# Two modulation groups spread over key, value and attention steps, and a projection with one PSUM bank per column block

### What is the reference?

```python
def encoder_layer(x, c, ...):
    mod = (jax.nn.silu(c) @ w_ada + b_ada)[:, None, :]
    shift1, scale1, gate1, shift2, scale2, gate2 = jnp.split(mod, N_MOD, axis=-1)
    h = rmsnorm(x, g_attn) * (1 + scale1) + shift1
    u, q, k, v = jnp.split(h @ w_in, [...], axis=-1)
    q, k = rmsnorm(q.reshape(b, t, N_HEADS, HEAD_DIM), g_q), rmsnorm(k.reshape(...), g_k)
    f_out = fourier_mix(u, w_fmix)                 # 2-D DFT over positions and 128 channels, then a 128x128 map
    a_out = neighbourhood_attention(q, k, v, rpb)  # 8 heads of 64, window 8 x 16 on a 64-wide grid
    mix = jnp.concatenate([rmsnorm(f_out, g_fout), rmsnorm(a_out, g_aout)], axis=-1) @ w_o
    x = x + gate1 * mix
    h2 = rmsnorm(x, g_ffn) * (1 + scale2) + shift2
    return x + gate2 * ((jax.nn.silu(h2 @ w_gate) * (h2 @ w_up)) @ w_down)
```

### What does the change do?

Group 1 is now multiplied one tile behind each key and value step, group 2 one tile in attention steps 1 to 8. Each Fourier unit is cut in two halves over two steps; its map follows three steps after the unit began, and ScalarE and VectorE take the split of the map's result straight from PSUM. More weight splits stand in the attention steps, and GpSimd's four splits of projection weights go to VectorE. The attention half is scaled by the ratio of the two norms before the projection, so that both halves of a block add up in one PSUM bank, with eight banks for eight blocks; four Fourier halves are multiplied in attention steps 10 to 13.

```diff
 UNITS = UD + KT * FF // 8
-LO_BY_POOL = tuple(range(UU + FT, UO + 4)) + tuple(range(UG + 7, UD, 4))
+LO_BY_POOL = tuple(range(UG + 7, UD, 4))
...
         return n % RING
     if n < UG:
-        return (1, 2, 3, 4, 5, 6, 7, 0)[n - UO]
-    return (8, 9, 10, 1, 2, 3, 4, 5, 6, 7, 0)[(n - UG) % RING_FF]
+        return (1, 2, 3, 4, 5, 6, 8, 9)[n - UO]
+    return (7, 0, 10, 1, 2, 3, 4, 5, 6, 8, 9)[(n - UG) % RING_FF]
...
     if n < UU:
         return max(n + 4, UV[0] + 4)
-    if n < UG:
-        return (21, 22, 23, 24, 25, 26, 27, 28)[n - UO]
     return min(n + 7, UNITS)
...
         K_BANK = (6, 0, 2, 6)
-        Q_BANK = (6, 4, 6, 4)
+        Q_BANK = (6, 7, 6, 7)
         V_BANK = (0, 1, 2, 3, 5)
-        S_BANK, T_BANK, U_BANK, AV_BANK = (0, 1), (2, 3), 5, (6, 4)
-        F_BANK, MIX_SUM = (7, 5), (7, 6)
-        O_BANK, X1_SUM = (2, 0, 4), 6
-        G_BANK = (4, 2, 0, 6)
-        D_BANK = (0, 1, 6, 7, 4, 5, 2, 3)
-
-
-        ADA_STEP = {UK + j: (ADA_GROUP + 2 * j, ADA_GROUP + 2 * j + 1) for j in range(FT)}
-        ADA_STEP |= {UV[j]: (2 * ADA_GROUP + 2 * j, 2 * ADA_GROUP + 2 * j + 1) for j in range(FT)}
+        S_BANK, T_BANK, U_BANK, AV_BANK, F_BANK = (0, 1), (2, 3), 5, 6, 4
+        MIX_SUM = F_BANK, AV_BANK
+        O_BANK, X1_SUM = (5, 0, 7, 1, 2, 3, 4, 6), 5
+        G_BANK = (0, 2, 6, 4)
+        D_BANK = (6, 7, 4, 5, 0, 1, 2, 3)
+
+
+        ADA_STEP = {UK + j: ADA_GROUP + j for j in range(FT)} | {UV[j]: ADA_GROUP + FT + j for j in range(FT)}
+
+        ADA_WITH = {7: (12,), 8: (13,), 9: (14,), 11: (15,), 13: (16,), 15: (17,), 17: (18, 19), 18: (20, 21), 19: (22, 23)}
         def ada_load(a):
...
                     eng.tensor_copy(out, part).then_inc(done, 1)
+        SPLIT_O = {5: 28, 7: 29}
+
         DOWN_LATE, DOWN_AFTER = FF - 1, 36
         DOWN_TILES = [t for t in range(KT * FF) if t != DOWN_LATE]
...
         STEPS = 3 * FT
-        U_AT = {0: 0, 2: 1, 4: 2, 6: 3}
-        SPLIT_AT = {0: 15, 2: 17, 4: 18, 6: 20}
-        F_AT = {7: (0, 1), 8: (2, 3)}
+        U_AT = {2 * g + half: (g, half) for g in range(FT) for half in range(2)}
+        F_AT = {2 * g + 3: g for g in range(FT)}
+        ADA_TURN = {s: 2 * ADA_GROUP - 1 + s for s in range(1, 9)}
+        SPLIT_AT = {1: 15, 2: 16, 4: 17, 5: 18, 7: 19, 8: 20, 9: 21, 10: 22, 11: 23, 12: 24, 13: 25}
+        OUT_AT = {10: 0, 11: 1, 12: 2, 13: 3}
         with nc.Block() as block:
...
-                    after(sp, w_used, before_of(n) + 1 if before_of(n) >= 0 else UO if n >= UO else 0)
-                    if slots[slot_of(n)] in (ADA, ADA + 8192) and n < UG + RING_FF:
+                    if before_of(n) >= 0:
+                        sp.wait_ge(w_used, before_of(n) + 1)
+                    elif slot_of(n) in (8, 9):
                         sp.wait_ge(ada_used, ADA_UNITS)
-                    if slot_of(n) == RING_FF - 1 and n < UG + RING_FF:
+                    elif slot_of(n) == 10:
                         sp.wait_ge(mix_summed, 2)
+                    elif n >= UO:
+                        sp.wait_ge(w_used, UO)
                     sp.dma_start(w_raw[slot_of(n)][:], weights[n].rearrange("p (k m) -> p k m", m=128)
                                  ).then_inc(w_in[slot_of(n)], 16)
...
-                for a in ADA_STEP[UK + 1]:
+                for a in range(ADA_OWN, ADA_OWN + ADA_RING):
                     load_ada(a)
-                for n in range(UU):
-                    load_w(RING + n)
-                    if n in ADA_STEP and n > UK:
-                        for a in ADA_STEP[n]:
-                            if a + 2 < ADA_UNITS:
-                                load_ada(a + 2)
-                for n in range(RING + UU, UNITS):
+                for n in range(RING, UNITS):
                     load_w(n)
+                    for a in ADA_WITH.get(n, ()):
+                        load_ada(a)
                 for o in range(KT):
                     sp.wait_ge(y_ready, 2 * o + 2)
...
                 pool.dma_start(mk_p[:], mask_p).then_inc(bias_in, 16)
                 pool.dma_start(nb_s[:], bias_s).then_inc(bias_in, 16)
...
                         act.activation(maps[:], bank[:, MAPS_BANK:MAPS_BANK + 2], ACT.Copy).then_inc(maps_ready, 1)
                     else:
                         root_k(j - 1)
-                    if j == FT - 1:
-                        copy_mod(1)
                     hi_until(split_until(UK + j))
...
                     if j == FT - 1:
-                        copy_mod(2)
+                        copy_mod(1)
                     act.wait_ge(w_used, UQ[j] + 1)
...
                     act.wait_ge(mix_summed, half + 1)
-                    act.activation(r_mix[:, 1 - half], bank[:, MIX_SUM[half], 0:OWN], ACT.Sqrt, scale=1.0 / 512,
+                    act.activation(r_mix[:, half], bank[:, MIX_SUM[half], 0:OWN], ACT.Sqrt, scale=1.0 / 512,
                                    bias=eps_t[:]).then_inc(mix_rooted, 1)
-                def hi_mix(k):
-
-                    act.activation(mix_hl[:, k, 0], mix[:, k], ACT.Copy, scale=vec[:, V_GF + k:V_GF + k + 1]
-                                   ).then_inc(mix_hi_ready[k // FT], 1)
+                def take_u(g):
+                    act.wait_ge(w_used, UU + g + 1)
+                    act.activation(ut[:, g], bank[:, U_BANK, 0:2 * OWN].rearrange("p (c n) -> p c n", c=2), ACT.Copy
+                                   ).then_inc(u_ready, 1)
+
+                def hi_fourier_mix(g):
+                    act.wait_ge(f_summed, g + 1)
+                    part = bank[:, F_BANK, 0:OWN]
+                    act.activation(mix_hl[:, g, 0], part, ACT.Copy, scale=vec[:, V_GF + g:V_GF + g + 1]).then_inc(mix_hi_ready[0], 1)
+                    act.activation(sq_mix[:, g], part, ACT.Square).then_inc(f_squared, 1)
+
+                def hi_attention_mix(i):
+                    act.wait_ge(mix_normed, i + 1)
+                    act.activation(mix_hl[:, FT + i, 0], mix[:, FT + i], ACT.Copy).then_inc(mix_hi_ready[1], 1)
...
                         act.wait_ge(s_biased, s + 1)
                         act.activation(p[:, s % 3, 0:n], p[:, s % 3, 0:n], ACT.Exp, scale=-1.0, bias=p_stat[:, 0, s:s + 1],
                                        accum_out=p_stat[:, 1, s:s + 1]).then_inc(s_exp, 1)
-                    if s in U_AT:
-                        g = U_AT[s]
-                        hi_until(SPLIT_AT[s])
-                        act.wait_ge(w_used, UU + g + 1)
-                        act.activation(ut[:, g], bank[:, U_BANK, 0:2 * OWN].rearrange("p (c n) -> p c n", c=2), ACT.Copy
-                                       ).then_inc(u_ready, 1)
-                    for g in F_AT.get(s, ()):
-
-                        act.wait_ge(f_summed, g + 1)
-                        act.activation(mix[:, g], bank[:, F_BANK[g % 2], 0:OWN], ACT.Copy).then_inc(f_copied, 1)
-                        act.activation(sq_mix[:, g], bank[:, F_BANK[g % 2], 0:OWN], ACT.Square).then_inc(f_squared, 1)
-                        act.wait_ge(f_copied, g + 1)
-                        hi_mix(g)
                     if 0 <= s - 2 < STEPS:
                         w = s - 2
...
                             act.activation(mix[64:128, FT + j, OWN_S:OWN], part[64:128, 64:128], ACT.Copy).then_inc(a_ready, 1)
                             act.wait_ge(a_ready, 4 * j + 4)
                             act.activation(sq_mix[:, FT + j], mix[:, FT + j], ACT.Square).then_inc(a_squared, 1)
-                            hi_mix(FT + j)
-                root_mix(0)
+                    if s in U_AT and U_AT[s][1] == 0 and U_AT[s][0]:
+                        take_u(U_AT[s][0] - 1)
+                    if s == 2 * FT:
+                        take_u(FT - 1)
+                    if s in F_AT:
+                        hi_fourier_mix(F_AT[s])
+                    if s == 9:
+                        copy_mod(2)
+                    if s == STEPS + 1:
+                        root_mix(0)
+                    if s in SPLIT_AT:
+                        hi_until(SPLIT_AT[s] + 1)
                 root_mix(1)
+                for i in range(FT):
+                    hi_attention_mix(i)
+                hi_until(27)
                 def square_x1(o):
                     act.wait_ge(x1_ready, 2 * o + 2)
-                    after(act, x1_summed, o - 1)
-                    act.activation(sqx[:, o % 2], own[:, o], ACT.Square).then_inc(x1_squared, 1)
+                    act.activation(sqx[:, o], own[:, o], ACT.Square).then_inc(x1_squared, 1)
...
+                act.wait_ge(w_used, UO + 1)
+                act.activation(h2[:, :, 0, OWN:MOVE], mod[:, SHIFT2 * KT:SHIFT2 * KT + KT], ACT.Copy).then_inc(shift_hi_ready, 1)
                 for o in range(KT):
-                    hi_until(split_until(UO + o))
                     act.wait_ge(w_used, UO + o + 1)
-                    after(act, o_summed, o - 1)
-                    b = O_BANK[o % len(O_BANK)]
```

(229 more changed lines are left out.)

### Where does the old version spend its time?

How to read it: one execution, slowest core, us unless ns; L and a number is a source line. 1 busy time by engine, 2 the same in 40 slices (tenths; PEclk the granted TensorE clock), 3 DMA queues, 4 the chain that set the end, 5 groups by cost and what they waited for, 6 DMA issues and landing times.

```text
span 395.9 us, 6156 instructions; the slowest of 8 cores (392.0 to 395.9 us)
## 1 busy us (share of the span) xinstructions
PE 365.4 (92%) x2404; PEld 323.4 (82%) x2404; DVE 262.5 (66%) x465; ACT 213.2 (54%) x406; POOL 64.8 (16%) x54
## 2 busy tenths in 40 slices
PE   0997899997999979899999969999999999999996
PEld 0994668775767647598889859999999999999996
DVE  2754319508647424375444998999999999799622
ACT  4853449633142122466787566877677777385400
POOL 0000000491000202804400000522222222000000
PEclk9999999999699998999999998999999999999999
DMA  7979996998565899613262751786868777839600
GB/s 214 338 219 308 340 326 198 295 316 258 208 234 160 300 293 336 230 58 102 79 245 58 259 162 43 247 236 216 226 229 237 221 219 241 228 117 341 173 17 20
DMA packets 21053, 84.63 MB, mean 214 GB/s; under 512 B 2448, under 2 KB 4128, under 8 KB 17824
## 3 DMA queue, kind: packets, MB, share of 16 engines
q1 hardware_dynamic: 20688, 81.98, 65.2%
q0 software_dynamic: 336, 2.26, 1.8%
HBM read 83.44 MB, written 0.79 MB: 213 GB/s over the span
## 4 chain that ended last, share of the span: by engine, by line
PE 65%; DMA 19%; DVE 9%; ACT 3%; SPq 2%; issue 1%; DVEq 0%
PE bank L1106 27%; DMA ada<-in_w_ada 16%; PE bank L1108 11%; PE bank L1156 5%; PE bank L1196 4%; DMA x_raw<-in_x_tok 3%; PE bank L1003 3%; PE bank L1098 2%; PE bank L1030 2%; DVE w_lo L715 2%; PE bank L1183 2%; PE bank L1224 2%; PE bank L1105 2%; ACT m L522 1%; DVE gu L933 1%
## 5 line engine op out<-in xcount | busy, mean ns | idle before, releaser
L1106 PE MATMUL bank<-h,w_hi 128*128 128x388 f32 (+1 forms) x384 | 114.1, 368 | 0.1
L715 DVE TENSOR_TENSOR w_lo<-w_raw,w_hi 128x1024 fp32r<-128x1024 f32 x76 | 90.5, 1222 | 27.8 <-ACT w_hi L469 27.8
L469 ACT ACTIVATE w_hi<-w_raw 128x1024 fp32r<-128x1024 f32 x90 | 90.7, 1047 | 10.5 <-DMA w_raw<-in_weights 10.5
L1108 PE MATMUL bank<-h,w_lo 128*128 128x194 f32 (+1 forms) x336 | 86.1, 256 | 0.0
L1106 PEld LDWEIGHTS bank<-h,w_hi 128*128 128x128 f32 x384 | 71.0, 193 | 1.2 <-issue 0.8
L1108 PEld LDWEIGHTS bank<-h,w_lo 128*128 128x128 f32 x336 | 66.0, 197 | 0.0
L462 POOL TENSOR_TENSOR w_lo<-w_raw,w_hi 128x1024 fp32r<-128x1024 f32 x14 | 35.0, 2506 | 128.4 <-ACT w_hi L469 128.4
L1106 PE MATMUL bank<-act_hl,w_hi 128*128 128x384 f32 x176 | 50.0, 358 | 0.0
L1108 PE MATMUL bank<-act_hl,w_lo 128*128 128x192 f32 x168 | 42.1, 251 | 0.0
L1003 PE MATMUL bank<-ada,silu_pad 128*32 128x512 f32 x192 | 25.2, 620 | 8.7 <-DMA ada<-in_w_ada 7.5
L1106 PEld LDWEIGHTS bank<-act_hl,w_hi 128*128 128x128 f32 x176 | 32.6, 188 | 0.0
(11 more groups left out here) (161 smaller groups left out, 657.6 us busy)
## 6 DMA issues: line engine op xcount, KB each, us to landing
w_raw<-in_weights SPq DMA_DIRECT2D x90, 512.0 KB, 4.7
ada<-in_w_ada SPq DMA_DIRECT2D x24, 1024.0 KB, 11.7
x_raw<-in_x_tok SPq DMA_DIRECT2D x12, 512.0 KB, 12.0
nb_s<-in_bias_s POOLq DMA_DIRECT2D x1, 1536.0 KB, 16.7
ts_raw<-in_tab_s SPq DMA_DIRECT2D x1, 768.0 KB, 9.6
own<-in_xt_own SPq DMA_DIRECT2D x1, 768.0 KB, 11.5
y_t<-y SPq DMA_DIRECT2D x8, 96.0 KB, 3.1
nb_p<-in_bias_p POOLq DMA_DIRECT2D x1, 384.0 KB, 18.4
```

Source lines behind the costliest of these rows:

```text
L469: act.activation(w_hi[s][:], w_raw[s][:], ACT.Copy).then_inc(w_hi_ready, 1)
L715: dve.tensor_tensor(w_lo[s][:], w_raw[s][:], w_hi[s][:].bitcast(F32), ALU.subtract).then_inc(w_ready["dve"], 1)
L1106: last = pe.matmul(out[:, 0:2 * n], w[0], both, start=start, stop=stop)
L1108: last = pe.matmul(out[:, 0:n], w[1], hi, start=False, stop=False)
```

### What were the times without the change?

| | before |
|---|---|
| time, median of 3 (lowest to highest) | 395.89 us (395.53 to 395.99) |
| the profiled execution's own time | 397.74 us |
| span of the slowest core | 395.9 us (cores 392.0 to 395.9) |
| busy TensorE / VectorE / ScalarE / GpSimd | 365.4 / 262.5 / 213.2 / 64.8 us |
| share of 16 DMA engines, hardware queue | 65.2%, 81.98 MB |
| modulation tiles, 1 MB each | 24, median 11.7 us from issue to landing |

### Did it help?

The edit cost 1.9% of the run time.

The changed kernel takes 403.78 us (402.67 to 408.83 in four executions) against 395.71 us before: a ratio of 1.019 with a 95% interval of 1.016 to 1.022. It is slower, outside the predicted range and on the other side of the forecast. The profiled execution took 402.67 us; its slowest core spans 400.6 us, and the cores lie far apart, 388.6 to 400.6 us where they lay between 392.0 and 395.9. The median core barely moved (392.2 after, 392.8 before). Ratios and their intervals leave out executions slowed as a whole (here the one of 408.83 us), and on the chip of the fifth to seventh experiment, where cores 4 to 7 had a lower clock in every execution of every kernel, only cores 0 to 3 are compared.

A forecast was written before the change was run, and what follows sets the result against it. TensorE, partly waiting for modulation tiles, was taken to bound the key and value steps, TensorE attention, VectorE the projection. Terms: -11 + 3.6 + 3 - 6.5 = about -11 us, hence 385 us, range 379 to 392.

The forecast's parts named there:

- Key and value steps: TensorE waits for modulation tiles and runs at lowered clock; halving the bytes per step returns 11 of 12.3 us.
- Attention steps: Eight modulation units move in, net zero overall; three more half products add 3.6 us, new waits 3 us.
- the term for new waits: In the attention steps, about ten entering splits and the single attention and Fourier banks cost 3 us of new waits.
- The sum of 14.5 us for attention: Attention takes in eight modulation units' TensorE time, three half products (3.6 us) and new waits (3 us).
- The strongest way to the other side: Tiles late in each of eight attention steps, some 2 us each, clock drops, softmax delayed; 400 us; slower 0.12.
- Projection: VectorE sets the pace; blocks fall from 3.38 to about 2.0 us; net -6.5 us.
- 11 us less 3.4 and 1.5: Projection: eight shorter blocks save 11 us, splits in or just ahead of the loop cost 3.4, later loop start 1.5.
- The products behind it: Products behind the projection stay bound by TensorE and just shift.

The follow-up runs named there:

- the fifth to seventh experiment: On one chip, slowest of cores 0 to 3: unedited change 407.4 us, modulation groups put back 409.4, tiles 18, 20 and 22 ahead in the load queue 399.8.
- the three groups of experiments: Unedited or edited versions of the changed kernel: four edited versions (ratios 0.994 to 1.002), then three versions (399.8 to 409.4 us), then two (395.77 and 403.70 us).

### Why was the prediction wrong?

The forecast was 385 us, 11 us faster; the kernel became 8 us slower (403.78 against 395.71 us). The main cause of the measured slowdown is the order of the load queue in the attention steps. Modulation tiles 18, 20 and 22 stand behind projection weights whose slots are freed only at the end of a Fourier unit, although the tiles' own buffers are free 2.7 us earlier. With these three tiles moved ahead of those weights and nothing else changed, the kernel took 395.77 us where the change took 403.70 us on the same chip: 7.9 us, and the ratio to the kernel before goes from 1.017 to 0.999. That accounts for the loss of 8 us, not for the missing gain of 11 us; the steps below show where that went.

Step by step, for the slowest core of each profile:

- **Key and value steps: 11 us of waits and clock were to come back, and the products of eight tiles, 7.9 us, to leave.** The first Fourier product starts 14.3 us earlier (155.0 in place of 169.3), not 19. The mechanism was right, as the tile waits there are nearly gone and the granted clock at 80 to 105 us rose from 0.88 to 1.00. The size was not. The last query block's chain (value copies, root, reciprocal, norms, squares) had run beneath two tile products and their wait; now TensorE waits 3.2 us for it, and runs at half clock for 6.8 us behind that, where 3.4 us stood near the end of these steps before. Putting 2.1 us of Fourier work into the gap gained nothing that could be told apart: the wait fell to 1.0 us and the scores then waited 2.4 us for VectorE.
- **Attention steps: 11.5 us of work moved in (7.9 of tile products, 3.6 of projection halves) and 3 us of new waits.** This is the step that failed, in the term for new waits. Attention, from the first Fourier product on, grew by 24.6 us (41.3 to 65.9), not 14.5. Most of the rest came with the late tiles: 3 us of waits for them, then a projection weight, asked for in the step right behind the one that lets its load start, that holds ScalarE for 3.0 us and TensorE for 2.4 us, and 6.8 us at half clock behind it. That last stall also came, with 0.8 to 1.9 us, on three cores that waited for no tile in these steps.
- **The sum of 14.5 us for attention was not right by its terms either.** With the tiles ahead and the weight splits one step later attention took 55.5 to 57.2 us on every core, close to the 55.8 us of the forecast. But with no modulation tile in it at all it took 51.1 and 51.5 us on two cores: the new steps alone cost 10 us where 6.6 (3.6 of halves and 3 of waits) were forecast, and the tiles then added 4 to 6 us in place of 7.9, as far as two chips can be set side by side. That these two misses cancel is luck.
- **The strongest way to the other side had the right effect, by another wait, with a price too high and a chance too low.** It said that a tile of 1 MB is late because its predecessor but one has to be used first, with 2 us at each of eight tiles and 400 us in the end. The waits came at three tiles at most and were 2.3 us at most, on some cores only. The buffer that it named was free in time; what the tile waited for was its place in the load queue, which is worked off in order, behind a weight that waits for something later. No term and no rival of the forecast has that queue. The forecast gave "slower" 0.12.
- **No term had the length of a load on the slowest core.** A tile's load took a median of 6.5 to 8.7 us in these steps, depending on the core, and the loop has room for about 6.6 (10.4 us of work in two steps, less 3.8 us of use and issue). The Trainium skill's "DMA: Bandwidth & Descriptors", section "Bandwidth", has 6.15 us for a 1 MB load issued from GpSimd with the other core of the pair idle, and says that with both cores streaming each gets roughly half of their memory's bandwidth. The loads here were issued from SyncE; their medians lie above that figure but short of twice it, and with the tiles ahead, 5.5 to 6.6 us by core, they lie partly below it, so here the measurement decides. The metric takes the slowest core: the median core was level (392.2 us), the slowest 4.7 us later in its profile.
- **Projection: 6.5 us less.** Right in size, but not in its terms. From the end of attention to the last sum of squares it took 28.9 us in place of 34.6, 5.7 us less. The terms as written, 11 us less 3.4 and 1.5, give 6.1 and not 6.5, so that the whole sum is 385.4 us. The loop over the blocks, from its first sum on, saved 10.3 us (17.4 in place of 27.7) where 11 less 3.4 were forecast, with a block at 1.75 us where 3.38 stood and 2.0 was forecast; and it began 11.5 us behind the start of the last attention product in place of 6.8, 4.7 us later and not 1.5, as four Fourier halves, some of them at half clock, now stand ahead of it with the ratio of the norms.
- **The products behind it only shift.** Right: 150.8 us after, 150.7 before.

On these numbers the change without the late tiles is a draw, not the gain that was forecast. With the modulation groups put back in the key and value steps and the rest of the change kept, two cores showed the account: the new attention steps cost 10 us (51.1 and 51.5 us against 41.3), of which 3.9 and 4.3 us are waits of a Fourier unit for ScalarE's copy of the one before, and 3.6 us (an estimate from half products of 1.2 us) the projection halves moved in; the projection gives 6 to 8 us back. What the remaining 2 us are was not tried apart. The other two comparable cores took 58.7 and 54.2 us, as a projection weight that had not landed held up its split there, and the kernel with the groups put back was no faster than the change (409.4 against 407.4 us on the slowest of these four cores).

### What carries over to other kernels?

When loads move to where the DMA engines look idle, write down for each the wait that stands ahead of it in its queue, not only the wait of its own buffer, and compare the whole turn (wait, issue, load, use) with the work between two uses, on the core with the slowest loads. Time regained in front of a chain on other engines is only worth what that chain leaves: look for what ran beneath the waits that are to go. And where the slowest of several cores is the metric, read the milestones of all cores, since a change can leave the median alone and lose on the spread.

### What did the runs show of the hardware?

- Short idle times of TensorE were followed by stretches at 1.2 GHz, a granted clock of one half, which lasted 3.4 or 6.8 us (10.2 us once, with the groups put back): on the slowest core a wait of 3.2 us that ended at 152.6 us was followed by 6.8 us, and one of 2.4 us that ended at 205.8 us by another 6.8 us (granted clock 0.66, 0.73 and 0.59 in the windows of 150 to 160, 205 to 210 and 210 to 215 us). The number of such stretches differed from core to core with the same program.
- The kernel before took 395.7 us beside the change, and 401.7, 413.2 and 396.4 us beside the three groups of experiments, which ran on three different chips. On the chips with 401.7 and 413.2 us every kernel profiled had a granted clock of 0.81 for 10 to 18 us in all within 71 to 92 us, on all eight cores and whatever edit was made, and more such stretches elsewhere; the profiles of the other two sessions have none. A ratio from one chip can't be set against one from another; the pair on one chip settled the case.
- While GpSimd subtracted its masks, VectorE's scaling of half a query block took 0.99 us, where it took 0.35 us before the change with those subtractions over (both 64 x 128 elements), and that lies on the bare query chain. The four scalings of one query block just ahead of the last sum took 2.8 to 3.5 us by core, in place of 1.1 on seven of the eight cores before the change. By these numbers some 2 us of the 3.2 us that TensorE waits for that chain are the masks', an estimate; no run moved them. The Trainium skill's "SBUF — State Buffer", section "Terms", says that the two engines share a port pair, that the lock on it is exclusive and that the loser blocks; the two durations agree with it.
